# Output gate as the first weight unit of a transformer kernel, in 384 KB pieces with X^T

**Trace summary.** One profiled execution on the slowest core, in us unless ns is written; L12 is line 12 of the kernel. 1 busy time (PEld: TensorE's weight loads), 2 busy tenths in 40 slices (PEclk: granted clock), 3 DMA queues, 4 the chain that ended last, 5 costly groups with the idle time before them and its releaser, 6 DMA issues.

```text
span 954.5 us, 14477 instructions
## 1 busy us (share of the span) xinstructions
PE 947.1 (99%) x5880; PEld 828.1 (87%) x5880; DVE 692.0 (72%) x996; ACT 523.2 (55%) x666; POOL 67.9 (7%) x148
## 2 busy tenths in 40 slices
PE   9999999999999999999999999999999999999997
PEld 9887899988888888888888888889999888888886
DVE  5787567877858777888885757677678677566575
ACT  6676867554446655556564535356545555354554
POOL 1020223252200000000000000000002000000000
PEclk9999999999999999999999999999999999999999
DMA  9744444443464565555555464653443536646451
GB/s 343 311 163 178 163 172 159 148 156 132 177 238 165 176 219 178 185 206 181 179 191 207 177 220 155 222 197 133 177 138 128 198 133 213 223 142 222 170 177 45
DMA packets 26098, 174.11 MB, mean 182 GB/s; under 512 B 3376, under 2 KB 3632, under 8 KB 5936
## 3 DMA queue, kind: packets, MB, share of 16 engines
q1 hardware_dynamic: 25312, 170.11, 49.6%
q10 hardware_dynamic: 720, 3.07, 0.8%
HBM read 172.12 MB, written 1.05 MB: 181 GB/s over the span
## 4 chain that ended last, share of the span: by engine, by line
PE 99%; DVE 1%; ACT 0%; issue 0%; POOL 0%; ACTq 0%; DVEq 0%; POOLq 0%
PE ps L390 52%; PE ps L397 25%; PE ps L401 13%; PE ps L503 1%; PE ps L746 1%; PE ps L777 1%; PE ps L761 1%; PE ps L810 1%; PE ps L671 1%; PE ps L593 0%; PE ps L618 0%; PE ps L824 0%; PE ps L791 0%; DVE X L2059 0%; ACT HG L1514 0%; PE ps L521 0%
## 5 line engine op out<-in xcount | busy, mean ns | idle before, releaser
L1553 DVE TENSOR_TENSOR wl<-raw,wh 128x2048 fp32r<-128x2048 f32 x152 | 347.7, 2290 | 37.6 <-ACT wh L1092 36.8
L1092 ACT ACTIVATE wh<-raw 128x2048 fp32r<-128x2048 f32 x155 | 296.1, 1911 | 34.6 <-PE ps L390 29.5
L397 PE MATMUL ps<-hT,wh 128*128 128x512 f32 x1056 | 247.8, 390 | 0.0
L397 PEld LDWEIGHTS ps<-hT,wh 128*128 128x128 f32 x1056 | 197.0, 188 | 40.3 <-issue 0.2
L390 PE MATMUL ps<-wh,hT 128*128 128x256 f32 (+1 forms) x864 | 220.9, 340 | 0.0
L390 PEld LDWEIGHTS ps<-wh,hT 128*128 128x128 f32 x864 | 149.1, 190 | 17.8 <-issue 1.3
L390 PE MATMUL ps<-wl,hT 128*128 128x256 f32 (+1 forms) x432 | 144.4, 334 | 0.0
L1396 ACT ACTIVATE Am<-ps 128x512 f32<-128x512 f32 x66 | 39.2, 593 | 178.4 <-PE ps L401 176.3
L401 PEld LDWEIGHTS ps<-hT,wl 128*128 128x128 f32 x1056 | 132.4, 191 | 3.4
L401 PE MATMUL ps<-hT,wl 128*128 128x256 f32 x1056 | 133.4, 283 | 0.0
L1638 DVE TENSOR_TENSOR PT<-ps,Am 128x256 f32<-128x256 f32 x132 | 49.8, 419 | 108.2 <-ACT Am L1396 108.0
(11 more groups left out here) (264 smaller groups left out, 804.6 us busy)
## 6 DMA issues: line engine op xcount, KB each, us to landing
raw<-in_units SPq DMA_DIRECT2D x155, 1024.0 KB, 4.8
BIGT<-in_bias ACTq DMA_DIRECT2D x1, 2048.0 KB, 7.6
BIGT<-in_first SPq DMA_DIRECT2D x4, 256.0 KB, 4.0
BIGT<-in_first SPq DMA_DIRECT2D x2, 512.0 KB, 6.6
raw<-in_units SPq DMA_DIRECT2D x2, 512.0 KB, 8.3
X<-in_x SPq DMA_DIRECT2D x1, 1024.0 KB, 15.3
Hn<-in_mem SPq DMA_DIRECT2D x1, 1024.0 KB, 10.9
XT<-in_mem_turned SPq DMA_DIRECT2D x1, 1024.0 KB, 12.9
```

Source lines behind the costliest of these rows:

```text
L397: pe.matmul(o, lh(k), hT_both(k), start=first and k == ks[0], stop=False)
L1092: act.activation(wh[j % NS][:, 0:n], raw[j % NR][:, 0:n], ACT.Copy).then_inc(w_hi, 1)
L1553: dve.tensor_tensor(wl[j % NS][:, 0:n], raw[j % NR][:, 0:n], wh[j % NS][:, 0:n].bitcast(F32), ALU.subtract).then_inc(w_lo, 1)
```

**Starting point.**

| | before |
|---|---|
| median of three (lowest, highest) | 956.32 us (956.19, 956.48) |
| the profiled execution's own time | 956.36 us |
| its span | 954.5 us |
| TensorE (PE) busy | 947.1 us, 99% |
| weight loads of TensorE (PEld) busy | 828.1 us, 87% |
| VectorE (DVE) busy | 692.0 us, 72% |
| ScalarE (ACT) busy | 523.2 us, 55% |
| chain that ended last | PE 99%, DVE 1% |
| mean granted TensorE clock | 0.999 |

**Task.**

```python
h = _rmsnorm(x, norm_mix_g[l])
z = h @ w_in[l].astype(jnp.float32)
(hq, hf, hi, hg, fq, fk, fv, ff, mq, gate_logits) = jnp.split(z, pts, axis=-1)
y_a = _hgrn2_mixer(hq, hf, hi, hg, lower_bounds[l], hgrn_norm_g[l])
...
# in the mixer: f from sigmoid(f_logit), silu(q), a scan over chunks, then
return o * jax.nn.silu(g_out.astype(jnp.float32))
```

**Modification.** The plan of units begins with the two halves of hg (tokens as rows) instead of hf's first half (features as rows). Each of the eight slices of the inner dimension now comes as 256 columns of X^T and 512 columns of hg, 384 KB instead of 256 KB for one slice. The forget columns keep their 24 products, from a small buffer `wf` of their own instead of slot 0. The high part of X^T's first slice moves from ScalarE to VectorE. After hg come hf, hq and hi; before, the order was hf, hq, hg, hi. On ScalarE and VectorE the gate's scaling, sigmoid and product move ahead of those of hf and hq. Banks change too: hg lies in 0 and 1, hf and hq's first half in banks of `T`, hq's second half in the next bank of `WF`, and the count of `WF` is then set to 6.

```diff
@@ -99,10 +98,9 @@

 def weight_plan(I):
     w_in, w_in2 = I["w_in"], I["w_in_2"]
-    plan = [("ff", cols(w_in, 3584, 8))]
+    plan = row_halves("hg", w_in, 1536)
     plan += [(("hf", u), cols(w_in, 512 + 256 * u)) for u in range(2)]
     plan += [(("hq", u), cols(w_in, 256 * u)) for u in range(2)]
-    plan += row_halves("hg", w_in, 1536)
     plan += row_halves("hi", w_in, 1024)
     for c in range(6):
         plan += row_halves(("gate", c), w_in, 4104 + 512 * c)
...
@@ -145,8 +143,8 @@

         NR, NS = 3, 3
         raw = [sb(f"raw{i}", 2048) for i in range(NR)]
-        wh = [sb(f"wh{i}", 2048, F32R) for i in range(NS)]
-        wl = [sb(f"wl{i}", 2048, F32R) for i in range(NS)]
+        Wh, Wl = sb("Wh", 2048 * NS, F32R), sb("Wl", 2048 * NS, F32R)
+        wh, wl = ([w[:, 2048 * i:2048 * i + 2048] for i in range(NS)] for w in (Wh, Wl))
         hT = sb("hT", 4096, F32R)
         hTh, hTl = hT[:, 0:2048], hT[:, 2048:4096]
         yTh, yTl = sb("yTh", 1024, F32R), sb("yTl", 1024, F32R)
...
@@ -240,7 +239,9 @@
         QA, KA = BIGT[:, 4096:5120], BIGT[:, 5120:6144]
         QB, KB = Q, K
         ROW = (slice(0, 64), slice(64, 128))
-        first = BIGT[:, 0:4096].rearrange("p (k s n) -> p k s n", s=2, n=256)
+        first = BIGT[:, :].rearrange("p (k n) -> p k n", n=768)
+        first_h, first_l = (w[:, 0:4096].rearrange("p (k n) -> p k n", n=512) for w in (Wh, Wl))
+        gate_columns, wf_h, wf_l = GT[:, 48:112], wf[:, 0:64], wf[:, 64:128]
         merged, times = BIGT[:, 0:2048], K[:, 0:256]
         OA = Sg
         PT2 = PT + [Hn[:, 512 * j:512 * j + 512] for j in range(4)]
...
@@ -303,13 +304,22 @@


         def x_first(k):
-            return first[:, k, 0, :]
+            return first[:, k, 0:256]

         def mem_turned(k):
             return XT[:, k * 256:k * 256 + 256]

-        def first_wide(w, ks):
-            return w[:, ks[0] * 256:ks[-1] * 256 + 256].rearrange("p (k n) -> p k n", n=256)
+        def w_first(k):
+            return first[:, k, 256:768]
+
+        def x_split(k):
+            return (xt_hi, k) if k else (x0_hi, 1)
+
+        def first_split(k, part, unit):
+            return (unit, k // 4 + 1) if k % 4 == 3 else (part, k + 1 - k // 4)
+
+        def first_done(k, part, unit):
+            return (unit if k % 4 == 3 else part), 1

         def hT_both(k):
             return hT[:, :].rearrange("p (s n) -> p s n", s=2)[:, :, k * 256:k * 256 + 256]
...
@@ -592,51 +602,50 @@
             for n in range(9):
                 pe.matmul(bank[5][:, 0:128], ones[:, :], ones[:, :], start=True, stop=True)

-            i_ff, b_ff = U["ff"], T.take()
+            b_ff = T.take()
             t_ff = take("ff", b_ff)
-            i, bs = U["hf", 0], [WF.take(), WF.take()]
-            ts = [take(("hf", 0, m), bs[m]) for m in range(2)]
-            for n, ks in enumerate(PIECES):
-                for k in ks:
-                    w = slice(k * 8, k * 8 + 8)
-                    (xh, xl), o = hT_at(k), t_ff[0:8, 0:256]
-                    pe.wait_ge(xt_hi, k + 1)
-                    if k == 0:
-                        pe.wait_ge(w_hi, i_ff + 1)
-                    pe.matmul(o, wh[i_ff][:, w], xh, start=k == 0, stop=False)
-                    pe.wait_ge(xt_lo, k + 1)
-                    pe.matmul(o, wh[i_ff][:, w], xl, start=False, stop=False)
-                    if k == 0:
-                        weights(i_ff)
-                    ins = pe.matmul(o, wl[i_ff][:, w], xh, start=False, stop=k == 7)
-                if n == LAST:
+            bs = [WF.take() for _ in range(2)]
+            ts = [take(("hg", m), bs[m]) for m in range(2)]
+
+            def first_products(k, x, w, begin, end):
+                for m in range(2):
+                    ins = pe.matmul(ts[m][:, :], x[:, m * 128:m * 128 + 128], w[:, k, :], start=begin, stop=end)
+                    if end:
+                        ins.then_inc(ps_full[bs[m]], 1)
+
+            for k in EIGHT:
+                (xh, xl), o, w = hT_at(k), t_ff[0:8, 0:256], slice(k * 8, k * 8 + 8)
+                pe.wait_ge(*x_split(k))
+                if k == 0:
+                    pe.wait_ge(ff_hi, 1)
+                pe.matmul(o, wf_h[:, w], xh, start=k == 0, stop=False)
+                pe.wait_ge(xt_lo, k + 1)
+                pe.matmul(o, wf_h[:, w], xl, start=False, stop=False)
+                if k == 0:
+                    pe.wait_ge(ff_lo, 1)
+                ins = pe.matmul(o, wf_l[:, w], xh, start=False, stop=k == 7)
+                if k == 7:
                     ins.then_inc(ps_full[b_ff], 1)
-                pe.wait_ge(*((w0_hi, n + 1) if n < LAST else (w_hi, i + 1)))
-                for m in range(2):
-                    for k in ks:
-                        for part, x in enumerate(hT_at(k)):
-                            pe.matmul(ts[m][:, 0:256], weight_left(i, 256, m * 128)[0](k), x, start=k == 0 and part == 0,
-                                      stop=False)
-                pe.wait_ge(*((w0_lo, n + 1) if n < LAST else (w_lo, i + 1)))
-                for m in range(2):
-                    for k in ks:
-                        ins = pe.matmul(ts[m][:, 0:256], weight_left(i, 256, m * 128)[1](k), hT_at(k)[0], start=False, stop=k == 7)
-                    if n == LAST:
-                        ins.then_inc(ps_full[bs[m]], 1)
-            unit_end[i_ff], unit_end[i] = full("ff"), full(("hf", 0, 1))
-            i, b = U["hf", 1], WF.take()
-            t = take(("hf", 1), b)
+                pe.wait_ge(*first_split(k, w0_hi, w_hi))
+                first_products(k, xh, first_h, k == 0, False)
+                first_products(k, xl, first_h, False, False)
+                pe.wait_ge(*first_split(k, w0_lo, w_lo))
+                first_products(k, xh, first_l, False, k == 7)
+            unit_end[U["hg", 0]] = unit_end[U["hg", 1]] = full(("hg", 1))
+            i, b = U["hf", 0], T.take()
+            t = take(("hf", 0), b)
             for m in range(2):
                 for n, ks in enumerate((EIGHT[0:4], EIGHT[4:8])):
                     if m == 0:
                         pe.wait_ge(*((w_lo, i + 1) if n else (w1_lo, 1)))
                     ins = three(t[:, m * 256:m * 256 + 256], weight_left(i, 256, m * 128), right(hT_at), ks, n == 0, n == 1)
             ins.then_inc(ps_full[b], 1)
-            unit_end[i] = full(("hf", 1))
-
-            rows_out(("hq", 0), WF)
-            rows_out(("hq", 1), T, mid=lambda: spread(0))
-            toks_halves("hg", WF, {})
+            unit_end[i] = full(("hf", 0))
+
+            rows_out(("hf", 1), T)
+            rows_out(("hq", 0), T, mid=lambda: spread(0))
+            rows_out(("hq", 1), WF)
+            WF.n = 6

             def forget_turn():
                 b = T.take()
...
@@ -1150,38 +1157,38 @@
             act.wait_ge(ones_set, 1)
             act.activation(lams, ones[:, 0:2], ACT.Copy).then_inc(*seq.next())
             act.wait_ge(gt_in, 16)
+            act.activation(wf_h, gate_columns, ACT.Copy).then_inc(ff_hi, 1)
             for n, ks in enumerate(PIECES):
                 act.wait_ge(first_in[n], 16)
-                gained_hi(ks, 0, x_first, xt_hi)
-                if n == 0:
-                    act.activation(wh[0][:, 0:64], GT[:, 48:112], ACT.Copy).then_inc(w_hi, 1)
-                act.activation(first_wide(wh[1], ks), first[:, ks[0]:ks[-1] + 1, 1, :],
-                               ACT.Copy).then_inc(*((w0_hi, 1) if n < LAST else (w_hi, 1)))
+                for k in ks:
+                    if k:
+                        gained_hi((k,), 0, x_first, xt_hi)
+                    act.activation(first_h[:, k, :], w_first(k), ACT.Copy).then_inc(*first_done(k, w0_hi, w_hi))
             for p in range(2):
                 c = slice(p * 1024, p * 1024 + 1024)
                 act.wait_ge(w1_in[p], 16)
                 act.activation(wh[2][:, c], raw[2][:, c], ACT.Copy).then_inc(*((w_hi, 1) if p else (w1_hi, 1)))
             hi_next[0] = 3
-            hi_to(U["hq", 1])
+            hi_to(U["hq", 0])
             act.wait_ge(x_in, 16)
             squares(0, 1)
             squares(0, 0)
-            hi_to(U["hg", 0])
+            hi_to(U["hq", 1])
+            act.wait_ge(rstd_made, 1)
+            for m in range(2):
+                half_scaled(Sg, "hg", m, rs0)
+            hi_to(U["hi", 0])
+            for m in range(2):
+                act.wait_ge(*free(("hg", m)))
+                act.activation(P[m][:, :], Sg[:, m * 512:m * 512 + 512], ACT.Sigmoid).then_inc(g_sig, 1)
             for u in range(2):
                 s = E0[:, u * 512:u * 512 + 512]
-                act.wait_ge(*free(("hf", 0, 1) if u == 0 else ("hf", 1)))
+                act.wait_ge(*free(("hf", u)))
                 act.activation(s, s, ACT.Sigmoid).then_inc(f_sig, 1)
             for u in range(2):
                 begin(("hq", u))
                 act.wait_ge(*free(("hq", u)))
```

(63 more changed lines are left out.)

**Outcome.** About level: a run takes 0.47% more time than it did.

| | before | after |
|---|---|---|
| median (lowest, highest) | 956.35 us (956.15, 956.59), 6 runs | 960.96 us (959.59, 962.66), 6 runs |
| the profiled execution's own time | 956.36 us | 960.82 us |
| its span | 954.5 us | 959.0 us |
| TensorE busy | 947.1 us | 948.4 us |
| mean granted TensorE clock | 0.999 | 0.997 |

The change makes the kernel 0.5% slower: the ratio is 1.0047, with a 95% interval of 1.0036 to 1.0058. The runs of after also lie 3 us apart, those of before 0.4 us.

A forecast was written before the change was run, and what follows sets the result against it. The prediction took TensorE, busy for 99% of the span, to bound the kernel, so only waits could move the time: 956.3 - 0.1 (start) + 3.0 (stall before hi) = 959.2 us, range 957.2 to 961.8 us.

The forecast's parts named there:

- The chain to the emptying: Before hi: VectorE's and ScalarE's work from the norm's broadcast to scaling hq's second half, 11.5 us, about 11.2 with overlaps.
- the count of 3.0 us: Between hq and hi: TensorE waits for bank 6, a stall of 2.6 us, up to 3.6, counted as 3.0.
- a unit that might land late: Before hi: the unit split first might land late behind the memory's 2 MB, raising the stall to up to 3.6 us.
- a microsecond or two: During the stall before hi: a falling clock could add this much; before, the granted clock is 0.999.
- the 0.7 us: At the start: first slice 1.77 us, next 1.05, about 0.7 us read as waiting; change counted -0.1, within 0.3 either way.
- TensorE has no slack later: After the stall before hi: nothing later on TensorE would absorb the 3.0 us.
- The time without a stall: At hq's end: 956.1 us, not slower, if VectorE emptied bank 6 before hi follows hq's second half; chance of same 0.16.

**Why the prediction was right in its mechanism and short by 1.8 us.**

**The main cause is the wait for a PSUM bank.** hq's second half and hi's first result, which follow one another on TensorE, share bank 6, and VectorE empties it 2.8 us after hq's end. TensorE stands from 42.99 to 45.93 us, 2.94 us in the profile. With hq's second half in bank 0 and nothing else changed, the wait is gone and the median falls from 960.96 to 958.09 us.

**The chain to the emptying was sized rightly, the count of 3.0 us in part by luck.** The prediction summed what VectorE and ScalarE must do between the norm's broadcast and the scaling of hq's second half to 11.2 us. The trace has 34.55 to 45.78, 11.2 us. It gave TensorE 8.6 us from the broadcast to hi; it took 8.7 (34.27 to 42.99). The difference of the two, 2.6 us, leaves out two handovers: 0.28 us from the broadcast to VectorE's first copy (34.27 to 34.55) and 0.15 us from the emptied bank to hi's first product. The prediction raised 2.6 to 3.0 for another reason, a unit that might land late (up to 3.6). In the change's profile no landing held VectorE up: it began the split (making the low part) of hi's first unit at 36.29 us, straight behind its scaling of hf. So 3.0 met the 2.94 because one term stood in for another. The late landing does occur: with products of ones put into the wait, hi's first unit landed a microsecond later in the profiled execution, and hi began 3.92 us after hq's end.

**Taking the whole loss as one wait failed.** The prediction left the clock after the wait out of its sum, as "a microsecond or two" that could come on top; it did come, and it is the 1.8 us but for 0.2. In the profile the granted clock is 0.50 from the wait's end to past 49 us, and hi's first products start 0.43 us apart instead of 0.23. At hi's first product TensorE is 2.96 us later than in the kernel before (45.93 against 42.97), after twelve products it is 4.55 us later; the difference, 1.6 us, is the clock. With products of ones in the wait the clock stayed at 1.00, and the median was 959.66 us, 1.3 us lower. The Trainium skill, "TensorE: Matmul & The Clock Gate", section "Wait — 56ns, not 53.3ns?", gives 426.7 ns from start to start for 512 columns at 1.2 GHz; the trace agrees, with 0.43 us.

**The start was read as waiting, and it is the clock.** The prediction took the 0.7 us by which the first slice of X^T and weights is longer than the next for waiting, and counted 0.1 us less at the start, at most 0.3 us more. In the kernel before, the same four products of 256 columns take 0.85 us in the first slice and 0.48 in the second, with no wait noted between them:

```profile
5.71 1.02 PE L618 MATMUL ps<-hT,wh 128*128 128x256 f32 x4
6.56 0.40 PE L623 MATMUL ps<-hT,wl 128*128 128x256 f32 x2
...
7.14 0.64 PE L618 MATMUL ps<-hT,wh 128*128 128x256 f32 x4
7.62 0.40 PE L623 MATMUL ps<-hT,wl 128*128 128x256 f32 x2
```

The trace has the clock's rise to 2.4 GHz at 6.56 us, so nearly all of the 0.7 us is slow products. In the change's profile the rise is at 4.79 us, ahead of the first slice, while hg's first product starts only at 6.02; hq ends at 42.99 us, where hi began at 42.97 before. The forecast of the start held there, but as the balance of an earlier clock and later data, which the prediction did not have. In other executions the balance is another: with bank 6 emptied earlier by VectorE, the profiled execution rose at 10.54 us and was 2.45 us late at hq's end, 1.8 us of it by slow products. There and in the change the products of ones, which run before any data has landed, end at about 5.1 us, and hg's first products begin at 6.0 to 6.7 us, with short gaps between; before the change there was no such gap, as the first product with X^T started at 5.03 us. With hq's second half in bank 0 the ten runs spread from 957.25 to 959.38; with two more products of ones besides, nine runs spread from 956.81 to 957.84. This fits a clock that rises late in some executions when TensorE has gaps at the start; that the gaps are the reason is not shown. It may be part of the change's own scatter between 959.6 and 962.7 us. How that scatter divides between the clock at the start, the clock after the wait and the landing of hi's first unit was not measured run by run.

**"TensorE has no slack later" held, but a second wait lay behind the first.** The change's profile is 4.55 us late after hi's twelve products and 4.5 us late at its end. With the bank's wait gone, TensorE waited 0.63 us at 61.45 us for the split of a later unit of weights, which ended at 61.40 us and not at 59.99 as before. The norm's broadcast comes one unit further on in the new order, and VectorE, which scales everything behind it, has not made all of that good by then; that this is the reason was not tested. In the change as made, TensorE is 4.5 us later there, and this wait does not show. It cannot be added to the bank's wait.

**A slip in a sum.** The time without a stall, given as 956.1 us, is 956.2 by the prediction's own terms, 956.3 less 0.1.

**What stays open.** With bank 0 and two more products of ones at the start, the median is still 1.4 us above before; 0.57 us of it is seen in the profile of the fastest run, where the product behind the split near 61 us starts at 61.10 us and not at 60.53. The rest, which only the other runs have, has no profile.

**What to carry to other kernels.**

When the order of units changes, list for each PSUM bank which result follows which: a result that takes the bank of the unit straight before it waits for all that the reading engines have queued ahead of the emptying, here 2.9 us. Work that hangs on one late broadcast (a norm's factor) moves with it, so a unit put ahead of the broadcast on TensorE delays the readers behind it: here VectorE's first scaling by 4.4 us (35.01 against 30.57). And price an idle stretch of TensorE with the clock: here 2.9 us of idling cost a further 1.6 us of slow products. Before calling a slow first slice a wait, compare the spacing of its products with that of the next slice.

**What was not expected of the hardware.**

The granted clock fell before the wait had ended: from 45.80 to 45.90 us it is 0.50, and TensorE, idle since 42.99 us, starts at 45.93. Idle times of 0.9 and 1.3 us, in the runs with bank 6 emptied earlier and with the wait filled, left it at 1.00. At the start the clock's first rise differs from execution to execution: it is on record at 6.56 us in the kernel before, at 4.79, 4.89, 5.54 and 5.58 us in four executions of the new order, and at 10.54 us in a fifth. Ahead of that rise the view of windows shows a granted clock of 1.00, although the products' pace of 0.43 us for 512 columns tells of 1.2 GHz; there the starts of the products have to be read.
